# A fused decoder step on eight cores: weight sums of the first feed-forward layer by adding DMAs, and a reordered state-space stage with its tables in PSUM banks 4 and 5

### What does this kernel compute?

```python
def sqrelu_mlp(x, w_up, w_down):
    return jnp.square(jax.nn.relu(x @ w_up)) @ w_down

# s5_mixer: per group of 16 channels, a diagonal complex recurrence over time
xr = jnp.einsum('ntgc,gpc->ntgp', ug, bbr)      # and xi
_, _, hr, hi = lax.associative_scan(combine, (a_r, a_i, xr, xi), axis=1)
y = einsum('ntgp,gcp->ntgc', hr, c_re) - einsum('ntgp,gcp->ntgc', hi, c_im) + d_skip * uf
y = gelu(y);  z = y @ w_glu;  out = z[..., :D_MODEL] * sigmoid(z[..., D_MODEL:])

# run_trunk: layer 0 = s5_mixer + MLP, then shared K/V, layer 1 = dilated attention + MLP, final norm
```

### Which lines change?

Layer 0: the quarters of each weight come one by one, 512 KB each, into eight places of their own, in the order of the products. Where a product takes a sum, POOL's queue issues a second DMA that adds another quarter from DRAM, or an already summed place from SBUF, onto what the place holds. POOL's arithmetic on weights goes. As an adding DMA can't subtract, some products come out with the opposite sign: data operands are negated (or relu applied with scale -1.0) and some accumulations subtract.

State-space stage: POOL scans 13 of 32 groups instead of 9; the copies `lam` go from DVE to ACT, and the moved sample state from DVE to POOL; T is written and read back in two halves, each with its own semaphore; the PE work on the second half waits alone, with two `take_u` ahead of that wait; the third slot of `take_u` uses banks 6 and 7, and the tables `fix_ps` and `pt_ps` lie in banks 5 and 4, so `pt_ps` is filled by ACT and no longer waits for the sample rows.

```diff
-T_IN = 16 * 2 * L
+T_IN = 16 * L
+Y_BANK = (0, 2, 6)
-SCAN_POOL = 9
+SCAN_POOL = 13
-        self.fix_ps = m.ps[:, 7, 0:(SEG - 1) * 4 * (NSEG - 1)]...
-        self.pt_ps = m.ps[:, 6, :]...
+        self.fix_ps = m.ps[:, 5, 0:(SEG - 1) * 4 * (NSEG - 1)]...
+        self.pt_ps = m.ps[:, 4, :]...
@@ sync, state-space
-        sp.wait_ge(f.k_kept, 4)
-        sp.dma_start(kd.rearrange("x c b n -> (x c) b n"), s.ksb[:]...).then_inc(f.k_written, 16)
-        sp.wait_ge(f.t_zero, 4)
-        sp.wait_ge(f.k_written, 16)
-        for t in range(0, L, 2):
-            copy_t(sp, t)
+        for b in range(2):
+            sp.wait_ge(f.k_kept, 2 * b + 2)
+            sp.dma_start(kd.rearrange("x c b n -> (x c) b n")[:, b], s.ksb[:, b]...).then_inc(f.k_written, 16)
+            sp.wait_ge(f.t_zero, 2 * b + 2)
+            sp.wait_ge(f.k_written, 16 * b + 16)
+            for t in range(0, L, b + 1):
+                copy_t(sp, b, t)
@@ scalar
+        act.wait_ge(f.k_kept, 4)
+        act.wait_ge(f.lf_made, 1)
+        nc.scalar.activation(s.pt_ps, s.pt[:], ACT.Copy).then_inc(f.tables, 1)
@@ vector
-        move_samples()
-        dve.wait_ge(f.ys_kept, 1)
-        step(nc.vector.tensor_copy(s.pt_ps, s.pt[:]))
+        dve.wait_ge(f.tables, 4)
@@ tensor
-        pe.wait_ge(f.t_in, T_IN)
         for k in range(KT):
+            if k == 0:
+                pe.wait_ge(f.t_in[0], T_IN)
+            elif k == KT // 2:
+                pe.wait_ge(f.k_kept, 4)
+                pe.wait_ge(f.local, 1)
+                take_u(0)
+                take_u(1)
+                pe.wait_ge(f.t_in[1], T_IN)
...
-        pe.wait_ge(f.k_kept, 4)
-        pe.wait_ge(f.local, 1)
-        for k in range(3):
-            take_u(k)
         take_states(0)
+        pe.wait_ge(f.ys_kept, 1)
+        take_u(2)
         take_states(1)
@@ layer 0
+PLAIN = ((A11, A21, A11, A12, A11, A12, A22), (A11, A21, A12, A12, A11, A11, A22))
+ONTO_SUM = ({1: A22, 2: ("sum", 1), 4: A21, 5: ("sum", 2)}, {1: A22, 4: A21, 5: ("sum", 1), 3: ("sum", 5)})
+MINUS = (1, 4, 5, 6)
-        self.s1 = at("S1", [128, 1024], F32, HIDH_AT + 28800)
-        self.s2 = at("S2", [128, 1024], F32, TOP_AT)
+        self.place = [at(f"PART{i}", [128, 1024], F32, place) for i, place in enumerate(
+            (HIDH_AT + 28800, TOP_AT, HIDH_AT + 20608, HIDH_AT + 24704, RAW_AT, RAW_AT + 4096, RAW_AT + 8192, RAW_AT + 12288))]
@@ sync
+        for i in range(N_ITEM):
+            if i >= N_PLACE:
+                item_free(i - N_PLACE)
+            elif i >= 2:
+                sp.wait_ge(s.w_lo, w_.raw_free((5, 6, 7)[i // 2 - 1]))
+            sp.dma_start(s.place[i % N_PLACE][:], part(i, PLAIN[i // 7 % 2][i % 7])).then_inc(s.part_in[i % N_PLACE], 16)
@@ gpsimd
-        def a_sum(c, kind, x):
...
-            nc.gpsimd.tensor_tensor(out, u, v, op).then_inc(s.a_made, 1)
+        def add_part(c, kind, p):
+            i = item(c, kind, p)
+            onto = ONTO_SUM[kind][p]
+            if isinstance(onto, tuple):
+                x = item(c, kind, onto[1])
+                summed(pool, x)
+                src = s.place[x % N_PLACE][:]
+            else:
+                src = part(i, onto)
+            pool.wait_ge(s.part_in[i % N_PLACE], part_count(i))
+            n, count = sum_of(i)
+            if count > 16:
+                pool.wait_ge(s.sum_in[n], count - 16)
+            pool.dma_start(s.place[i % N_PLACE][:], src, accum_op=ALU.add).then_inc(s.sum_in[n], 16)
...
+        for c in range(N_SEVEN):
+            for p in (1, 4, 5, 3):
+                add_part(c, DOWN, p)
             for x in range(4):
...
                 b_sum(c, x)
+                if x == 1:
+                    add_part(c + 1, UP, 1)
+            for p in (2, 4, 5):
+                add_part(c + 1, UP, p)
@@ vector
-            tt(quarter(s.wl, i), weights(c, kind)[p], f32(quarter(s.wh, i)), ALU.subtract).then_inc(s.w_lo, 1)
+            tt(quarter(s.wl, i), s.place[i % N_PLACE][:], f32(quarter(s.wh, i)), ALU.subtract).then_inc(s.w_lo, 1)
-                    ins = tt(dst, dst, both(o), ALU.add)
+                    ins = tt(dst, dst, both(o), ALU.subtract if p in MINUS else ALU.add)
```

More of the change, by code:

```diff
@@ L207, in __init__ @@
         self.fix_tmp = at("FIX", [128, SEG - 1, 4, NSEG - 1], F32, RAW_AT + 8192)
-        self.fix_ps = m.ps[:, 7, 0:(SEG - 1) * 4 * (NSEG - 1)].rearrange("p (i q s) -> p i q s", i=SEG - 1, q=4)
-        self.pt_ps = m.ps[:, 6, :].rearrange("p (a i q) -> p a i q", a=2, q=NQ)
+        self.fix_ps = m.ps[:, 5, 0:(SEG - 1) * 4 * (NSEG - 1)].rearrange("p (i q s) -> p i q s", i=SEG - 1, q=4)
+        self.pt_ps = m.ps[:, 4, :].rearrange("p (a i q) -> p a i q", a=2, q=NQ)
         self.h0 = at("H0", [128, 2, NQ], F32, SMALL_AT + 1824)
@@ L261, in __init__ @@
             sig(n) for n in ("step_v", "act_v", "c_kept", "params", "pw_made", "tables", "g_kept", "dgm_made"))
-        self.local, self.k_written, self.t_in = (sig(n) for n in ("local", "k_written", "t_in"))
-        self.squared, self.summed, self.root, self.u_made, self.u_pool, self.u_zero, self.b_zero = (
-            sig(n) for n in ("squared", "summed", "root", "u_made", "u_pool", "u_zero", "b_zero"))
+        self.local, self.k_written = (sig(n) for n in ("local", "k_written"))
+        self.t_in = [sig(f"t_in{b}") for b in range(2)]
+        self.squared, self.summed, self.root, self.u_made, self.u_pool, self.zeros = (
+            sig(n) for n in ("squared", "summed", "root", "u_made", "u_pool", "zeros"))
         self.parts_kept, self.norms = (sig(n) for n in ("parts_kept", "norms"))
@@ L290, in turned @@
     def turned(self, k):
-        bank = 2 * (k % SLOTS)
+        bank = Y_BANK[k % SLOTS]
         return self.m.ps[:, bank:bank + 2, :].rearrange("p b (t j) -> p (b t) j", j=NCH)
@@ L318, in s5_phase, with copy_t @@
     kd = a["k_dram"]
[L320 to L324, removed]
+    def copy_t(queue, b, t):
+        dst = s.t[GC * t:GC * t + GC, b, :, t:L].rearrange("p x t m c -> p x (t m c)")
+        queue.dma_start(dst, kd[:, :, b, 0:KROW * (L - t)].rearrange("x c n -> c x n")).then_inc(f.t_in[b], 16)
     def bank4(lo, n):
@@ L474, in _ @@
         sp.dma_start(m.gain[:, 0:6, :], a["gains"]).then_inc(f.misc_in, 16)
-        sp.wait_ge(f.k_kept, 4)
-        sp.dma_start(kd.rearrange("x c b n -> (x c) b n"), s.ksb[:].rearrange("p b t m c -> p b (t m c)")).then_inc(f.k_written, 16)
-        sp.wait_ge(f.t_zero, 4)
-        sp.wait_ge(f.k_written, 16)
-        for t in range(0, L, 2):
-            copy_t(sp, t)
+        for b in range(2):
+            sp.wait_ge(f.k_kept, 2 * b + 2)
+            sp.dma_start(kd.rearrange("x c b n -> (x c) b n")[:, b], s.ksb[:, b].rearrange("p t m c -> p (t m c)")).then_inc(f.k_written, 16)
+            sp.wait_ge(f.t_zero, 2 * b + 2)
+            sp.wait_ge(f.k_written, 16 * b + 16)
+            for t in range(0, L, b + 1):
+                copy_t(sp, b, t)
         sp.wait_ge(f.lf_made, 1)
-        sp.wait_ge(f.t_in, T_IN)
+        for b in range(2):
+            sp.wait_ge(f.t_in[b], T_IN)
         sp.dma_start(m.h[:], a["x_cols"]).then_inc(f.cols_in, 16)
@@ L497, in _ @@
         step = Chain(pool, f.step_p)
-        nc.gpsimd.memset(s.u2[:, G * UC:G * UC + 32], 0.0).then_inc(f.u_zero, 1)
-        nc.gpsimd.memset(s.bblk[:], 0.0).then_inc(f.b_zero, 1)
+        nc.gpsimd.memset(s.u2[:, G * UC:G * UC + 32], 0.0).then_inc(f.zeros, 1)
+        nc.gpsimd.memset(s.bblk[:], 0.0).then_inc(f.zeros, 1)
         pool.wait_ge(f.pw_made, 1)
@@ L542, in _ @@
         nc.gpsimd.tensor_tensor(*last, ALU.add).then_inc(f.local_pool, 1)
+        pool.wait_ge(f.rs_ready, 1)
+        tmp = s.rt[:, 0:2, 0:2 * NQ].rearrange("p x (i q) -> p x i q", i=2)
+        for x in range(2):
+            ins = nc.gpsimd.tensor_tensor(tmp[:, x], s.h0[:], bc(s.pw[:, x, 4, :], 1, 2), ALU.mult)
+        step(ins)
+        nc.gpsimd.tensor_tensor(s.stmp[:, 0], tmp[:, 0, 0], tmp[:, 1, 1], ALU.subtract)
+        nc.gpsimd.tensor_tensor(s.stmp[:, 1], tmp[:, 0, 1], tmp[:, 1, 0], ALU.add).then_inc(f.s_state, 1)
         pool.wait_ge(f.moved, 1)
-        pool.wait_ge(f.k_written, 16)
+        pool.wait_ge(f.k_written, 32)
         for n, k in enumerate(FIX_POOL):
@@ L584, in spread_b @@
         def spread_b(r):
-            act.wait_ge(f.b_zero, 1)
+            act.wait_ge(f.zeros, 2)
             half = slice(64 * r, 64 * r + 64)
@@ L617, in _ @@
                 spread_b(ch - 3)
+        for i in range(2):
+            nc.scalar.activation(s.lam[:, 0, i], s.pw[:, 0, 8, :], ACT.Copy)
+        nc.scalar.activation(s.lam[:, 1, 0], s.pw[:, 1, 8, :], ACT.Copy)
+        nc.scalar.activation(s.lam[:, 1, 1], s.pw[:, 1, 8, :], ACT.Copy, scale=-1.0).then_inc(f.lam_made, 1)
         act.wait_ge(f.et_ready, 8)
@@ L626, in _ @@
         act.wait_ge(f.inc_done, NQ)
-        act.wait_ge(f.u_zero, 1)
+        act.wait_ge(f.zeros, 1)
         for b in range(4):
@@ L634, in _ @@
```

(145 more changed lines are left out.)

### What did one profiled run look like?

How to read it: one execution, slowest core, us unless ns; L and a number is a source line. 1 busy time by engine, 2 the same in 40 slices (tenths; PEclk the granted TensorE clock), 3 DMA queues, 4 the chain that set the end, 5 groups by cost and what they waited for, 6 DMA issues and landing times.

```text
span 1140.3 us, 20056 instructions; the slowest of 8 cores (1125.7 to 1140.3 us)
## 1 busy us (share of the span) xinstructions
PE 1015.4 (89%) x8312; PEld 976.0 (86%) x8312; DVE 820.1 (72%) x1156; ACT 486.5 (43%) x717; POOL 377.1 (33%) x307
## 2 busy tenths in 40 slices
PE   4682989999789899999898988999989998999996
PEld 3572989999689899889898988999978886999996
DVE  7998832355989879797979697764446655799664
ACT  5460462234433445353544445353112232666552
POOL 6970910022594656463636461241200000000000
PEclk9886999999899999999999999999979998999987
DMA  7007114210213131312222222211982312677620
GB/s 205 1 23 176 41 64 162 75 43 32 74 38 112 37 112 37 111 47 102 74 75 74 75 75 103 106 38 37 306 267 75 112 38 91 258 254 251 254 75 24
DMA packets 19674, 118.47 MB, mean 104 GB/s; under 512 B 3040, under 2 KB 4960, under 8 KB 6528
## 3 DMA queue, kind: packets, MB, share of 16 engines
q1 hardware_dynamic: 17328, 109.62, 28.1%
q0 software_dynamic: 1104, 6.52, 1.7%
q10 hardware_dynamic: 1152, 1.05, 0.6%
HBM read 114.50 MB, written 2.68 MB: 103 GB/s over the span
## 4 chain that ended last, share of the span: by engine, by line
PE 47%; DVE 16%; issue 10%; DMA 5%; POOL 4%; ACT 2%; DVEq 0%; POOLq 0%; ACTq 0%
PE PS L2758 10%; DVE WL L2005 5%; PE PS L2461 5%; PE PS L2464 5%; PE PS L2462 5%; DVE H L2082 4%; PE PS L2759 4%; PE PS L2633 3%; DMA SMASK<-c_smask 3%; POOL S L1554 2%; DVE BOP L2066 2%; PE PS L2675 2%; DMA RAW<-w_split 2%; PE PS L2715 2%; PE PS L2513 1%
## 5 line engine op out<-in xcount | busy, mean ns | idle before, releaser
L2513 PE MATMUL PS<-XBH,WH 128*128 128x322 f32 x448 | 141.8, 316 | 12.8 <-DVE HR L2062 7.5
L2495 PE MATMUL PS<-BOP,WH 128*128 128x322 f32 x392 | 124.9, 319 | 30.9 <-DVE H L2082 24.2
L2514 PE MATMUL PS<-XBL,WH 128*128 128x322 f32 x448 | 140.7, 314 | 0.0
L2515 PE MATMUL PS<-XBH,WL 128*128 128x322 f32 x448 | 140.6, 314 | 0.0
L2497 PE MATMUL PS<-BOP,WL 128*128 128x322 f32 x392 | 123.0, 314 | 0.0
L2496 PE MATMUL PS<-BOP,WH 128*128 128x322 f32 x392 | 122.6, 313 | 0.0
L2495 PEld LDWEIGHTS PS<-BOP,WH 128*128 128x128 f32 x392 | 75.0, 191 | 37.1 <-issue 37.1
L2513 PEld LDWEIGHTS PS<-XBH,WH 128*128 128x128 f32 x448 | 86.0, 192 | 15.0 <-DVE WL L2005 8.4
L2005 DVE TENSOR_TENSOR WL<-RAW,WH 128x1024 fp32r<-128x1024 f32 x60 | 91.1, 1524 | 3.3 <-ACT WH L1694 3.3
L1694 ACT ACTIVATE WH<-RAW 128x1024 fp32r<-128x1024 f32 x60 | 62.9, 1049 | 55.6 <-PE PS L2497 34.2
L2514 PEld LDWEIGHTS PS<-XBL,WH 128*128 128x128 f32 x448 | 86.3, 193 | 0.0
(11 more groups left out here) (434 smaller groups left out, 2831.7 us busy)
## 6 DMA issues: line engine op xcount, KB each, us to landing
RAW<-w_split SPq DMA_DIRECT2D x46, 1024.0 KB, 4.8
RAW<-w_whole SPq DMA_DIRECT2D x26, 1024.0 KB, 6.1
RING<-w_whole SPq DMA_DIRECT2D x22, 1024.0 KB, 5.3
U<-x_turned SPq DMA_DIRECT2D x4, 1040.0 KB, 13.6
H<-x_cols SPq DMA_DIRECT2D x1, 2576.0 KB, 10.8
MASK<-c_mask POOLq DMA_DIRECT2D x1, 1728.0 KB, 13.1
KC<-cache_k POOLq DMA_DIRECT2D x1, 1152.0 KB, 20.3
VCACHE<-cache_v POOLq DMA_DIRECT2D x1, 1152.0 KB, 26.9
```

The source lines that it names most:

```text
L2495: mm(out, wh[:, at], bh[:, k], start=(k == 0 and p not in ONTO[DOWN]), stop=False, skip_group_check=True)
L2513: mm(out, wh[:, at], bh[:, k], start=(k == 0 and p not in ONTO[UP]), stop=False, skip_group_check=True)
L2514: mm(out, wh[:, at], bl[:, k], start=False, stop=False, skip_group_check=True)
L2515: ins = mm(out, wl[:, at], bh[:, k], start=False, stop=(k == KT // 2 - 1), skip_group_check=True)
```

### How long did it take before?

| | |
|---|---|
| time, median of 3 | 1138.6 us (1138.52 to 1140.56) |
| profiled execution, its own time | 1142.11 us |
| its span, slowest core (3) | 1140.3 us (cores 1125.7 to 1140.3) |
| PE busy | 1015.4 us, 89% |
| DVE busy | 820.1 us, 72% |
| ACT busy | 486.5 us, 43% |
| POOL busy | 377.1 us, 33% |
| moved by DMA | 118.47 MB, mean 104 GB/s |
| weight splits, 128x1024, x60 and x45 | DVE 1524 and 1465 ns each |
| POOL sums S from RAW, x15 | 2633 ns each |

### What happened to the run time?

The kernel now needs 2.5% less time.

| | before | after |
|---|---|---|
| time, median of 5 | 1138.6 us | 1112.6 us |
| ratio of the times | | 0.9753 (95%: 0.9719 to 0.9788) |
| profiled execution, its own time | 1142.1 us | 1105.5 us |
| mean span of the eight cores there | 1132.8 us | 1097.2 us |
| DVE / POOL busy on the slowest core | 820.1 / 377.1 us | 749.3 / 258.6 us |

The kernel is 26 us faster. The profiled pair lies 36.6 us apart, more than the medians, so from it I take what stages and instructions do, and from the timed runs what the change is worth. Every run was profiled in one execution, and such single executions differ by a few us where nothing was changed: with the feed-forward part alone, layer 0 starts 2.0 us earlier than before although all that runs ahead of it is the same.

What follows compares the result with a forecast made beforehand. The prediction took PE to set the time in both places touched. From 1138.6 us it subtracted 16 us for the feed-forward layer and 4 us for the state-space stage, giving about 1119 us, range 1103 to 1136.

Steps and rivals of the forecast that it cites:

- PE bounds both places, and waits for a late DVE: Feed-forward layer and state-space stage: PE sets the time; much of its feed-forward idle time is DVE late beside POOL.
- Half of these waits go: 12 us: Feed-forward layer: half of PE's waits for DVE go once POOL's weight sums are taken away, 12 us.
- Only the short sums of the data operand stay on POOL, and 4 us more come from the first chunk: Feed-forward layer: POOL keeps only short data sums; about 4 us more from 300 to 340 us, partly by clock.
- The DMA traffic fits: Feed-forward layer: about 11 MB per chunk in 55 us, 200 GB/s against 77 to 85 before, should fit.
- the strongest way to the other side: Feed-forward layer: adding DMAs land late, each chunk loses 2 to 3 us of PE, 1150 us; chance of slower 0.11.
- The state-space stage: 4 us: State-space stage: two take_u, about 5 us, move into PE's idle time; the second half of T no sooner; 4 us.
- The sum: 1119 us: Whole kernel: 1138.6 - 16 (feed-forward) - 4 (state-space) = about 1119 us.
- the first term: Feed-forward layer: 16 us, from 12 us of PE's waits for DVE and about 4 us from 300 to 340 us.

Runs made afterwards that it cites:

- the feed-forward part alone: Only the feed-forward layer 0 part of the change, on the kernel before, with the state-space stage as before: 1117.4 us, ratio 0.9804.
- the state-space part alone: Only the state-space stage part of the change, on the kernel before, with feed-forward layer 0 as before: 1134.4 us, ratio 0.9956.

### Why was the prediction right, and which of its terms missed?

In feed-forward layer 0 the hidden units go by eight chunks; an up half of a chunk makes them, a down half uses them, and all but the last down half have seven products each. The length of the layer is that of these fifteen halves on the mean of the cores.

The main cause: the change takes POOL's arithmetic on the weights away, and that frees DVE, which paced PE in the down halves (busy 28.3 of 30.1 us before, 22.3 of 27.0 after). With the adding DMAs kept and POOL made to do useless sums for about as long as before (235.5 us of that layer, 237.1 before), the layer took 438.7 us again instead of 414.0 (437.5 before the change) and the kernel 1135.5 us instead of 1112.6.

- **PE bounds both places, and waits for a late DVE.** Right for the feed-forward layer and the state-space stage. PE's wait for DVE's accumulation into H fell from 24.2 to 7.1 us. A down product gives PE 3.56 us of work; DVE's part of it, undisturbed, is one weight split (1.22 us), one split of the data operand (0.83 us) and two accumulations (1.55 us), which overlap by a little and took 3.35 us in all. So DVE had about 0.2 us to spare in a product, and what POOL added to a split beyond that came to lie on PE.
- **Half of these waits go: 12 us.** The mechanism was right, the size too small. The up halves of chunks 1 to 6 gave 3.4 us and the down halves 18.5 us together, 21.9 us: PE stood idle 16.0 us less in them, and its same matmuls took 5.8 us less. More than half of the waits went (24.0 to 6.6 us on the mean of the cores), and the forecast had no term for faster matmuls outside the first chunk. The data split too went from 1712 to 918 ns beside a quieter POOL, and DVE then had no stretched operation left in most down products. The budget of 3.35 against 3.56 us would have told that nearly the whole excess of 5.2 us per down half (30.1 against 24.9 us) was at stake; it fell to 2.1 us.
- **Only the short sums of the data operand stay on POOL, and 4 us more come from the first chunk.** Wrong as a step. In the first down half POOL also scales H, in four operations of 128x1288 of over 3 us each, as it did before. The up half gained 7.2 us, and the down half lost 5.5 us to a stall beside these, together 1.7 us. On six of eight cores one DVE split of 128x644 stood 15.06 to 15.09 us beside POOL's scaling of H, and PE's clock fell behind it (0.63 to 0.84 from 300 to 320 us on those cores, 1.00 on the other two). That half took 41.1 to 43.1 us on the six cores, 35.3 and 36.1 us on the two, and 34.9 us on the mean core before.
- **The DMA traffic fits.** Right: 219 to 228 GB/s were moved from 400 to 600 us, about 200 were forecast, and the strongest way to the other side, adding DMAs that land late and 1150 us, did not come. ACT does wait 20.7 us for adding DMAs in this layer, and I can't say how much this is of the 2.1 us by which a down half still exceeds an undisturbed one.
- **The state-space stage: 4 us.** Right in size: done alone it took the time from 1138.6 to 1134.4 us (2.6 to 7.4 us by the interval). PE's wait for the second half of T ended no sooner (99.6 us on the mean core before and after), and what was won is work that now runs in the idle time ahead of it: two `take_u`, as forecast, and half of the sample rows, which were not counted. The first states start 8.8 us earlier, the gated product 6.5 us, as the third `take_u` now stands between the states. That the time fell by less than the start of the gated product, and so met the 4 us, is not explained.
- **The sum: 1119 us** for a measured 1112.6: 20 us forecast, 26 measured, 21.2 by the feed-forward part alone and 4.2 by the state-space part alone. What is missing is the first term.

Three readings of the profile before were a little off, and nothing hangs on them: PE idles 6.6 to 7.6 us in each hundred from 400 to 700 us (7 to 8 were named), the four POOL sums have medians of 2.4 to 3.2 us (2.4 to 3.1), and DMA moved 74 to 85 GB/s there (77 to 85).

Not all of DVE's operations were stretched. With a busy POOL the splits, which have two SBUF inputs, took 1465 to 1712 ns on the mean (1233 and 918 ns after); the accumulations into H, with one input in PSUM, took 814 ns before and 819 ns after, and ACT's 128x1024 copies 1049 to 1051 ns in both kernels. This agrees with the Trainium skill, SBUF — State Buffer, section Who interferes with whom: a DVE instruction with two SBUF inputs contends with a GpSimd instruction that reads SBUF, one with at most one SBUF input does not, and ACT waits on nobody.

### What carries over to other kernels?

Add up, for the stage that matters, what each engine has to do per unit of the bounding engine's work, with the undisturbed durations (the minimum or median, not the mean), or read it off a stretch where it runs without a gap, as durations can overlap (3.60 us in sum here, 3.35 us in fact). If a second engine comes close to the bound (here within 6%), what stretches its operations beyond that slack is on the critical path, and work taken off a third engine can be worth more than the waits show. To prove such a cause, put the load back without its use: useless operations on the suspected engine, in gaps where nobody waits for it; and compare how far the stretched durations came back, not the time alone.

### What the hardware did that I had not expected

One DVE instruction can stand far longer than any single POOL instruction beside it. Core 0 of the kernel after, timeline:

```profile
299.07 6.12 POOL L1644 TENSOR_TENSOR H<-H,MS 128x1288 f32<-128x1288 f32 x2
...
300.32 15.08 DVE L2131 TENSOR_TENSOR BOP<-TMP,BOP 128x644 fp32r<-128x644 f32 x1 [2.15 <-ACT BOP L1822]
...
304.83 1.85 POOL L1635 TENSOR_TENSOR HR<-HR 128x644 f32<-128x644 f32 x1
...
306.93 3.54 POOL L1644 TENSOR_TENSOR H<-H,MS 128x1288 f32<-128x1288 f32 x1
309.80 2.05 POOL L1635 TENSOR_TENSOR TMP<-HR,TMP 128x644 f32<-128x644 f32 x1
311.19 3.51 POOL L1644 TENSOR_TENSOR H<-H,MS 128x1288 f32<-128x1288 f32 x1
```

and core 2, the same instructions of the same execution:

```profile
305.77 6.55 POOL L1644 TENSOR_TENSOR H<-H,MS 128x1288 f32<-128x1288 f32 x2
...
306.74 2.75 DVE L2131 TENSOR_TENSOR BOP<-TMP,BOP 128x644 fp32r<-128x644 f32 x1 [1.45 <-ACT BOP L1822]
```

On core 2 the split ended within the stretch of the two scalings, after 2.75 us. On core 0 it began 1.25 us into the first scaling (0.97 us on core 2) and ended at 315.4 us, after POOL's last scaling (314.7 us), six POOL operations and a DMA issue later. The Trainium skill (SBUF — State Buffer, section Summary: rules for kernel authors) says that where a DVE instruction has two SBUF inputs and the GpSimd instruction reads SBUF, the second one to issue fully blocks until the first finishes. Core 2 fits this: the split ended 3.7 us after the first scaling began, and one scaling takes about 3.3 us. Core 0 goes beyond it: the split stood through the five POOL operations that followed the first as well. With POOL's first scaling held back until this split was done, the split took 0.83 us on all cores, and on seven cores another split, of 128x1024, stood 8.5 us later in POOL's row of operations. That POOL's row of operations keeps DVE out is what both cases suggest; that DVE is passed over at each change of operation is argued, not shown. Why DVE gets its turn on some cores and not on others was not found.
